# The short GDN sequences of a hybrid decoder step: all heads at once, states updated in place

### What does this kernel compute?

```python
def step(S, inp):                      # C = 64 for the prompt, 4 for a short sequence
    u_c, w_c, q_c, k_c, attn_c, gt = inp
    v_new = u_c - jnp.einsum('bhcd,bhde->bhce', w_c, S)
    o = jnp.einsum('bhcd,bhde->bhce', q_c, S) + jnp.einsum('bhcs,bhse->bhce', attn_c, v_new)
    S = S * gt[..., None, None] + jnp.einsum('bhcd,bhce->bhde', k_c, v_new)
    return S, o
#   u, w: solutions of (I + strict lower part of (beta k) k^T * decay) x = beta v, beta k exp(g)
# then: o = rms_norm(o, o_norm) * silu(z); y = o @ gdn_w_out
```

### Which lines change?

The fifth chunk and the head-by-head step are replaced. Of the short tokens, decays, scores and the powers for the inverse are made between the products of the last two prompt chunks; the inverse of a block of four tokens is I - N + N^2 - N^3. All 64 states are loaded into 8 buffers of 512 KB, five in the space of the raw weights and three in space of the prompt's inverse. Keys and queries of all heads are then multiplied with the states, with the tokens as the stationary operand and the states as the moving one, heads 0 to 3 in one half of the output rows and heads 4 to 7 in the other, summed over the sequences in PSUM. One product pair per head gives solved values and one the outputs. The keys are spread over the sequences instead of the values, and the new states are written over the old ones and stored. The squares of the output norm begin before the states are changed, and their sums stand between the products of the changes. The first four weight units of `gdn_out` are no longer loaded before the short step.

```diff
+        at = [region + 12288]
+        SF = [place("mF0", [P, 4, NB * 2 * NS], F32, at)]
+        S0g = {6: place("mS6", [P, NB, P], F32, at)}
+        KQt = place("mAR", [P, HG, 2 * NS], F32, at)
+        assert at[0] <= region + 26624
+        at = [region + 26624]
+        RZ = place("mRZ", [P, 4, P], F32, at)
+        EGb = place("mEG", [P, HG, NS], F32, at)
+        small = [place(f"ms{i}", [P, 4, NS], F32, at) for i in range(2)]
+        at = [region + 38912]
+        SF.append(place("mF1", [P, 4, NB * 2 * NS], F32, at))
+        S0g[3] = place("mS3", [P, NB, P], F32, at)
+        VZ = place("mVZ", [P, HG, 2 * NS], F32, at)
+        assert at[0] <= region + 53248
+        S0g[7] = place("mS7", [P, NB, P], F32, [region])
+        at = [raw_at]
+        for hh in (0, 4, 1, 5, 2):
+            S0g[hh] = place(f"mS{hh}", [P, NB, P], F32, at)
+        rsc = place("mrs", [P, 3, 4], F32, at)
+        MB8 = place("mMB", [P, 4, NB], F32, at)
+        NKQ = place("mNKQ", [P, 4, 2, NS], F32, at)
+        small.append(place("ms2", [P, 4, NS], F32, at))
+        assert at[0] <= raw_at + 4 * KTO * P * 4
+        at = [tb_at + 3 * T * 4]
+        small += [place(f"ms{3 + n}", [P, 4, NS], F32, at) for n in range(4)]
...
-            for c in (NCH - 2, NCH - 1):
-                read_state(c)
-                new_state(c)
-                outputs(c)
+            a, b = NCH - 2, NCH - 1
+            read_state(a)
+            sample_scores_pe(pe)
+            new_state(a)
+            sample_keys_pe(pe)
+            outputs(a)
+            read_state(b)
+            sample_square_pe(pe)
+            new_state(b)
+            sample_cube_pe(pe)
+            outputs(b)
...
+            sample_first_act(act)
...
+            decayed(NCH - 2)
+            sample_fill_pool(pool)
+            decayed(NCH - 1)
...
+            corrected(NCH - 2)
+            sample_rows_dve(dve)
+            state(NCH - 2)
+            sample_masks_dve(dve)
+            corrected(NCH - 1)
+            sample_square_dve(dve)
+            state(NCH - 1)
+            sample_keys_dve(dve)
...
+        ORDER = (0, 4, 1, 5, 2, 6, 3, 7)
+        SCALE_ACT = (4, 5, 6)
+        SCALE_POOL = (0, 1, 2, 3, 7)
+        HALVES = (slice(0, 64), slice(64, P))
+        ROWS = (slice(0, NS), slice(64, 64 + NS))
+        ONES = (slice(NS, 64), slice(64 + NS, P))
...
+        def sample_scores_pe(pe):
+            pe.wait_ge(S["wt_cp"], NCH)
+            pe.wait_ge(S["u_cp"], NCH)
+            for hh in range(HG):
+                mm = pe.matmul(ps[:, 0, NS * hh:NS * hh + NS], gs["g"][0:NS, NCH, hh:hh + 1].broadcast_to([NS, P]),
+                               M["cum4"][0:NS, 0:NS], start=True, stop=True)
+            mm.then_inc(S["m_pe"], 1)
+            for i, n in enumerate(("gc", "beta", "egd")):
+                for r in (*ROWS, *ONES):
+                    mm = pe.matmul(ps[r, 1, HG * i:HG * i + HG], M["ident"][0:NS, 0:NS], gs[n][0:NS, NCH, :], start=True, stop=True)
+            mm.then_inc(S["m_pe"], 1)
+            pe.wait_ge(S["m_act"], ACT_STEP["q"])
+            for hh in range(HG):
+                mm = pe.matmul(ps[HALVES[hh // 4], 2, 64 * (hh % 4):64 * (hh % 4) + 64], KQt[:, hh, :], KQt[:, hh, :], start=True, stop=True)
+            mm.then_inc(S["m_pe"], 1)
+        def sample_keys_pe(pe):
+            for hh in range(HG):
+                mm = pe.matmul(ps[HALVES[hh // 4], 3, P * (hh % 4):P * (hh % 4) + P], KQt[:, hh, :], M["ident"], start=True, stop=True)
+            mm.then_inc(S["m_pe"], 1)
+        def rows_product(pe, bank_, cols, n, st, mv):
+            for h2 in range(4):
+                for rows in ROWS:
+                    mm = pe.matmul(ps[rows, bank_, cols + n * h2:cols + n * h2 + n], st[rows, h2, :], mv[rows, h2, :], start=True, stop=True)
+            mm.then_inc(S["m_pe"], 1)
+        def sample_square_pe(pe):
+            pe.wait_ge(S["m_dve"], DVE_STEP["nt"])
+            rows_product(pe, 4, 0, NS, NT, Nn)
+        def sample_cube_pe(pe):
+            pe.wait_ge(S["m_dve"], DVE_STEP["y"])
+            rows_product(pe, 4, 4 * NS, NS, NT, Yy)
+        def sample_pe(pe):
+            pe.wait_ge(S["m_act"], ACT_STEP["v"])
+            pe.wait_ge(S["m_fill"], 5)
+            pe.wait_ge(S["m_dve"], DVE_STEP["am"])
+            def out(hh):
+                return ps[HALVES[hh // 4], 5, P * (hh % 4):P * (hh % 4) + P]
+            for h2 in range(4):
+                two = (h2, 4 + h2)
+                for hh in two:
+                    states_in(pe, hh)
+                    pe.matmul(out(hh), VZ[:, hh, :], M["ident"], start=True, stop=False)
+                for b in range(NB):
+                    for hh in two:
+                        mm = pe.matmul(out(hh), window(hh, b), S0g[hh][:, b, :], start=False, stop=(b == NB - 1))
+                        if b == NB - 1:
+                            mm.then_inc(S["wq_mm"], 1)
+            pe.wait_ge(S["m_dve"], DVE_STEP["l"])
+            pe.wait_ge(S["m_act"], ACT_STEP["rz"])
+            rows_product(pe, 1, 0, P, Ll, RZ)
+            pe.wait_ge(S["m_act"], ACT_STEP["z"])
+            pe.wait_ge(S["m_dve"], DVE_STEP["z"])
+            for h2 in range(4):
+                for hp in range(2):
+                    mm = pe.matmul(ps[:, 4 * hp, NS * h2:NS * h2 + NS], RZ[HALVES[hp], h2, :], GQ[HALVES[hp], h2, :], start=True, stop=True)
+            mm.then_inc(S["m_pe"], 1)
+            pe.wait_ge(S["m_act"], ACT_STEP["o"])
+            pe.wait_ge(S["o_cp"], NCH + 1)
+            for i in range(HG):
+                change_pe(pe, i)
+                if i > 1:
+                    onorm_sum(pe, i - 2)
+        def change_at(i):
+            return (6, 2, 0)[i % 3]
+        def change_pe(pe, i):
+            hh = ORDER[i]
+            rows = ROWS[hh // 4]
+            if i > 2:
+                pe.wait_ge(S["sts_up"], i - 2)
+            for b in range(NB):
+                mm = pe.matmul(ps[:, change_at(i) + b // 4, P * (b % 4):P * (b % 4) + P], KDm[hh % 4][rows, b, :], RZ[rows, hh % 4, :],
+                               start=True, stop=True)
+            mm.then_inc(S["kvs_mm"], 1)
...
+        def sample_first_act(act):
+            act.wait_ge(C["f7_mm"], NCH)
+            act.wait_ge(S["u_mm"], NCH)
+            act.activation(KQt[:, :, 0:NS], s_row(1), ACT.Copy).then_inc(S["m_act"], 1)
+            act.activation(KQt[:, :, NS:2 * NS], s_row(0), ACT.Copy).then_inc(S["m_act"], 1)
+            act.activation(VZ[:, :, 0:NS], s_row(2), ACT.Copy, scale=-1.0).then_inc(S["m_act"], 1)
...
+        def sample_act(act):
+            def scaled(hh):
+                act.wait_ge(S["wq_mm"], ORDER.index(hh) + 1)
+                for b in range(NB):
+                    e = act.activation(S0g[hh][:, b, :], S0g[hh][:, b, :], ACT.Copy, scale=EGb[:, hh, TS * b + TS - 1:TS * b + TS])
+                e.then_inc(S["m_scale_a"], 1)
+            for hh in SCALE_ACT[0:2]:
+                scaled(hh)
+            act.wait_ge(S["wq_mm"], HG)
+            act.activation(RZ[:, :, :], blk(5, 0, P), ACT.Copy).then_inc(S["m_act"], 1)
+            act.wait_ge(S["m_pe"], PE_STEP["z"])
+            act.activation(RZ[ROWS[0], :, :], blk(1, 0, P)[ROWS[0]], ACT.Copy).then_inc(S["m_act"], 1)
+            act.wait_ge(S["m_pe"], PE_STEP["o"])
+            for hp in range(2):
+                act.activation(whole(ot)[:, 4 * hp:4 * hp + 4, TP:T], blk(4 * hp, 0, NS), ACT.Copy).then_inc(S["m_act"], 1)
+            scaled(SCALE_ACT[2])
...
+            dve.wait_ge(S["m_pe"], PE_STEP["scores"])
+            scores = blk(2, 0, 64)
+            dve.tensor_tensor(Nn[:, :, :], NKQ[:, :, 1, :], scores[:, :, 0:NS], ALU.mult).then_inc(d, 1)
...
+            dve.transpose(NT[:, :, :].rearrange("p h t -> p (h t)"), Nn[:, :, :].rearrange("p h t -> p (h t)")).then_inc(d, 1)
...
+        def sample_square_dve(dve):
+            dve.wait_ge(S["m_pe"], PE_STEP["square"])
+            for r in ROWS:
+                dve.tensor_tensor(Yy[r, :, :], Nn[r, :, :], blk(4, 0, NS)[r], ALU.subtract).then_inc(S["m_dve"], 1)
+        def sample_keys_dve(dve):
+            d = S["m_dve"]
+            dve.wait_ge(S["m_pe"], PE_STEP["cube"])
+            dve.wait_ge(d, DVE_STEP["diff"])
+            for r in ROWS:
+                dve.tensor_tensor(Ll[r, :, :], IN[r, :, :], blk(4, 4 * NS, NS)[r], ALU.add).then_inc(d, 1)
+            dve.wait_ge(d, DVE_STEP["mb"])
+            for h2 in range(4):
+                dve.wait_ge(S["o_mm"], NCH - 1 if h2 < 2 else NCH)
+                k = ps[:, 3, P * h2:P * h2 + P].unsqueeze(1).broadcast_to([P, NB, P])
+                dve.tensor_tensor(KDm[h2][:, :, :], k, over(MB8[:, h2, :], P), ALU.mult).then_inc(d, 1)
+        def sample_dve(dve):
+            dve.wait_ge(S["m_pe"], PE_STEP["z"])
+            dve.tensor_copy(RZ[ROWS[1], :, :], blk(1, 0, P)[ROWS[1]]).then_inc(S["m_dve"], 1)
+            for i, hh in enumerate(ORDER):
+                if hh in SCALE_ACT:
+                    dve.wait_ge(S["m_scale_a"], SCALE_ACT.index(hh) + 1)
```

(194 more changed lines are left out.)

192 lines of the change are left out of this document (15 added, 177 removed).

### What did one profiled run look like?

How to read it: one execution, slowest core, us unless ns; L and a number is a source line. 1 busy time by engine, 2 the same in 40 slices (tenths; PEclk the granted TensorE clock), 3 DMA queues, 4 the chain that set the end, 5 groups by cost and what they waited for, 6 DMA issues and landing times.

```text
span 2928.3 us, 60596 instructions
## 1 busy us (share of the span) xinstructions
PE 2693.1 (92%) x26449; PEld 2559.0 (87%) x26449; DVE 1150.6 (39%) x1414; ACT 870.7 (30%) x1195; POOL 1018.4 (35%) x475
## 2 busy tenths in 40 slices
PE   7999999997888899999999999889778888999997
PEld 7999989985874789999899999889567857899997
DVE  3333127826524443331333321451464555433312
ACT  4222233332321332222322222343533322422221
POOL 3444333424411324443334443233033412344432
PEclk9999999998986899999999999899879999999998
DMA  3222221220002222222222222122000021222321
GB/s 143 86 86 99 90 81 59 86 70 1 2 23 101 65 67 90 88 95 89 67 74 90 88 96 84 51 80 69 34 2 4 4 70 58 66 87 87 99 88 50
DMA packets 53581, 202.72 MB, mean 69 GB/s; under 512 B 6320, under 2 KB 6448, under 8 KB 53424
## 3 DMA queue, kind: packets, MB, share of 16 engines
q1 hardware_dynamic: 53424, 200.35, 20.5%
HBM read 190.65 MB, written 9.67 MB: 68 GB/s over the span
## 4 chain that ended last, share of the span: by engine, by line
PE 84%; DVE 7%; issue 6%; ACT 1%; POOL 1%; DMA 1%; SPq 0%; POOLq 0%; DVEq 0%; ACTq 0%
PE ps L334 22%; PE ps L332 22%; PE ps L333 22%; PE ps L350 2%; PE ps L351 2%; PE ps L352 2%; PE ps L2224 1%; PE ps L2216 1%; PE ps L388 1%; PE ps L633 1%; PE ps L2172 1%; PE ps L2167 1%; PE ps L1537 1%; DVE sFM L2394 1%; PE ps L638 1%
## 5 line engine op out<-in xcount | busy, mean ns | idle before, releaser
L302 POOL TENSOR_TENSOR wlo<-raw,whi 128x1024 fp32r<-128x1024 f32 (+1 forms) x269 | 719.3, 2674 | 1245.1 <-ACT whi L277 1245.1
L332 PE MATMUL ps<-xh,whi 128*128 128x272 f32 x3664 | 1059.8, 289 | 19.2 <-POOL wlo L302 18.4
L334 PE MATMUL ps<-xh,wlo 128*128 128x272 f32 x3664 | 1063.7, 290 | 0.0
L333 PE MATMUL ps<-xl,whi 128*128 128x272 f32 x3664 | 1056.1, 288 | 0.0
L332 PEld LDWEIGHTS ps<-xh,whi 128*128 128x128 f32 x3664 | 692.5, 189 | 25.4 <-POOL wlo L302 16.5
L333 PEld LDWEIGHTS ps<-xl,whi 128*128 128x128 f32 x3664 | 693.4, 189 | 0.0
L334 PEld LDWEIGHTS ps<-xh,wlo 128*128 128x128 f32 x3664 | 691.2, 189 | 0.0
L277 ACT ACTIVATE whi<-raw 128x1024 fp32r<-128x1024 f32 (+1 forms) x269 | 305.8, 1137 | 1154.5 <-PE ps L334 1134.6
L334 PE MATMUL ps<-mh,wlo 128*128 128x272 f32 x1408 | 406.1, 288 | 0.0
L333 PE MATMUL ps<-ml,whi 128*128 128x272 f32 x1408 | 405.4, 288 | 0.0
L332 PE MATMUL ps<-mh,whi 128*128 128x272 f32 x1408 | 405.0, 288 | 0.0
(11 more groups left out here) (460 smaller groups left out, 3244.1 us busy)
## 6 DMA issues: line engine op xcount, KB each, us to landing
raw<-w SPq DMA_DIRECT2D x253, 512.0 KB, 3.5
raw<-w SPq DMA_DIRECT2D x64, 704.0 KB, 4.1
h<-xT SPq DMA_DIRECT2D x4, 544.0 KB, 9.2
yT<-h SPq DMA_DIRECT2D x4, 544.0 KB, 2.7
Sst<-state_gdn SPq DMA_DIRECT2D x4, 512.0 KB, 3.6
SG<-state_gdn SPq DMA_DIRECT2D x4, 512.0 KB, 3.5
gdn_s_s<-gG SPq DMA_DIRECT2D x4, 512.0 KB, 2.7
gdn_s_s<-gT SPq DMA_DIRECT2D x4, 512.0 KB, 2.6
```

What stands on the lines that cost most here:

```text
L302: pool.tensor_tensor(wlo[two][:, 0:kt * P], raw[slot][:, 0:kt * P], whi[two][:, 0:kt * P].bitcast(F32), ALU.subtract).then_inc(w_lo, 1)
L332: pe.matmul(o, wh, hi[:, r, :], start=(start and k == 0), stop=False)
L333: pe.matmul(o, wh, lo[:, r, :], start=False, stop=False)
L334: mm = pe.matmul(o, wl, hi[:, r, :], start=False, stop=(stop and k == kt - 1))
```

### How fast was the old version?

| | |
|---|---|
| measured, median of 3 (lowest to highest) | 2925.96 us (2919.52 to 2931.86) |
| profiled execution, its own time | 2930.13 us |
| its span in the trace | 2928.3 us |
| mean granted clock of TensorE | 0.953 |
| TensorE matmul busy | 2693.1 us (92%) |
| VectorE, ScalarE, GpSimd busy | 1150.6, 870.7, 1018.4 us |
| chain of waits, share on TensorE | 84% |

### What happened to the run time?

Change in run time: -1.2%.

The changed kernel takes 2889.84 us (median of 4, 2888.47 to 2891.16), the kernel before 2926.72 us (median of 4) beside it. The ratio is 0.9876 with a 95% interval of 0.9854 to 0.9898: faster by 36 us by the ratio (30 to 43). The profiled execution took 2891.16 us, its span is 2889.4 us, 38.9 us shorter than before.

A forecast was written before the change was run, and what follows sets the result against it. TensorE was taken to bound the kernel, but not the short-sequence step. The step's terms summed to 60 us instead of 101.5, 42 us less; with 2 us off for new waits, 40 us less: 2886 us, range 2874 to 2904.

The forecast's parts named there:

- The bottleneck: Whole kernel: TensorE bounds it, except in the short-sequence step, where eight heads run one behind another through four engines.
- The path: Short-sequence step: all 101.5 us lie on the path, no output projection starts before it; later projection weight loads cost nothing.
- The sum: From the last prompt state to the reciprocal of the output norm: 60 us instead of 101.5, so 42 us less.
- solve and root: Short-sequence step: values, solve and outputs with their copies 6 us; square root and its table 2.5 us.
- the longer tail: Prompt's tail: scores, inverse and key copies move there, where TensorE is idle 8 of 23 us; 4 us more.
- Reads, 18 us for 72 products: Reading the states in the short-sequence step: 72 products at 0.26 us each at full clock, 18 us.
- State changes, 16 us for 64 products: Changing the states after the solved values and outputs: 64 products on TensorE, 16 us.
- strongest rival: Reads and changes run at clock 0.50: 42 us become 84, tail stretches 10 us, about 8 us lost, 2934 us; no separate chance.
- The norm's sums, 8 us: Sums of the output norm on TensorE: 8 us, all but two of them between the state changes.
- early states: Short-sequence step: the states are in SBUF early.
- the other engines: Beside TensorE's run: ScalarE, GpSimd and VectorE scale and add the states at under 2 us each.

### Why was the prediction right, and which of its sizes were not?

- **The forecast.** 2886 us, 40 us less than before; the kernel took 2889.8 us, 37 us less.
- **What set the time.** The main cause of the 38.5 us by which the output norm's reciprocal starts earlier is less work and fewer stages in series on TensorE's path through the short sequences. TensorE's busy time from the end of the prompt's outputs to the reciprocal fell from 82.2 to 52.3 us, its idle time from 14.2 to 3.0 us, and the prompt's tail ends 2.6 us later. By stage there are three shares. 18.6 us were won from the first state read to the reciprocal (73.9 to 55.3 us). 12.5 us came from a shorter score and inverse stage (22.5 to 10.0 us when it stays in series). About 6 us came from placing that stage in the prompt's last gaps. The last us is within the shift from trace to trace. With the states as the stationary operand again and little else changed, the part behind the first read took 76.8 us, as long as the old head-by-head step, and the kernel 2913.0 us instead of 2889.8. So the operand order of the reads carries the first share. Some 10 us of that share are the granted clock, an estimate: 8 old reads took 1.95 us at a clock of 1.00, and all 64 took 25.4 us in the old kernel.
- **The bottleneck: wrong.** The prediction opened with TensorE bounding the kernel but not this step, and described a chain of heads through four engines. TensorE was busy 65.7 of the 73.9 us of the old head-by-head step, at a clock of 0.62, and 16.5 of the 22.5 us of the old fifth chunk. The waits that went are 11 us; the larger part of the gain is work of TensorE that went, or ran at a higher clock.
- **The path.** The prediction put the whole short step on the path that sets the end and nothing of the change behind the reciprocal. That held: the reciprocal starts 38.5 us earlier, the span is 38.9 us shorter. The weights of the output projection, now loaded later, cost nothing: TensorE waits 7.8 us for the first unit's split in both kernels.
- **The sum.** It said 60 us from the last prompt state to the reciprocal; 60.3 us were measured. That it fits so closely is luck. Some 17 us too much stood in it (reads 10, the tail 4, solve and root 1.5 to 2 each), and 18 us too little (changes and sums). The 4 us for the longer tail did not belong in it at all, as the tail lies ahead of the last prompt state.
- **Reads, 18 us for 72 products: too much.** 7.9 us were measured. It took the 0.26 us of a full 128x128 product. Each of these fills half of the output rows, and neighbours in opposite halves overlap. With the heads' reads one behind the other instead, the 64 products that read states took 12.1 us, against 7.7 side by side. The Trainium skill, page "TensorE: Matmul & The Clock Gate", section "Part 3: Packing small matmuls — row/col tiling", says that products in different column tiles of the array run at the same time. The traces agree: 0.12 us each side by side against 0.19 us apart.
- **State changes, 16 us for 64 products: too little.** 27.3 us, since the granted clock was 0.51 there, the lower of its two levels (1.2 GHz). The prediction's strongest rival, that the clock would not stay up in reads and changes, came true for the changes and not for the reads. With products over all 128 rows in the same places, which gives wrong states, the clock came back to 1.00, the changes took 17.5 us and the kernel 2874.3 us.
- **The norm's sums, 8 us: too little.** 15.5 us. That they cost the same wherever they are put was the wrong step: among the changes they run at the changes' clock, and they keep neighbouring heads' changes from overlapping. With all sums behind the changes the kernel took 2880.0 us, 10 us less.
- **The tail, early states and the other engines.** The tail was put at 4 us more and took 3.4. That the states are there in time was right; with the fetch begun only at the last prompt state TensorE waited 6.2 us and the kernel took 2897.2 us. Scaling a head's states was put under 2 us on each engine. ScalarE took 2.4 us and GpSimd 1.9, and TensorE waited for neither in the changes.

### What carries over to other kernels?

When small products stand in series, count which operand streams: 64 reads with the states streaming past 64 stationary columns took 7.7 us, the reads with 8 columns streaming past the states 25.2 us. By estimate some 10 us of the difference came from the clock, which fell under them, and the slow clock was passed on to what came behind. A stage that keeps TensorE busy at the lower clock is no place to hide other products of TensorE; look at the granted clock of the stretch before filling it. And look at the terms when a sum comes out right: here 17 us too much and 18 us too little were in it. Before calling a step a chain of waits, add up how long the busiest engine works in it: here it was 66 of 74 us.

### What did the runs show of the hardware that wasn't expected?

- The granted clock can fall with no wait ahead of it. With the states stationary and 8 columns streaming, TensorE's last wait ended at 851.3 us; the clock was 1.00 until 858 us, 0.73 in the next microsecond and 0.50 from then on.
- The clock can also stay low under steady work. With the state changes over 32 rows it was 0.51 while TensorE was busy 38.6 of 39.4 us. With products over 128 rows in the same places it fell within a microsecond of the same point, behind the waits of the solve, but was back at 1.00 from 871 us on. Whether the rows or the values in them make the difference is not shown.
- The Trainium skill, "TensorE: Matmul & The Clock Gate", section "HAM oscillation — how this bites in real kernels", describes the fall as following idle gaps of TensorE. The fall behind the solve has waits ahead of it (2.3 of 4.5 us busy); the fall under the 8 streaming columns has none, and there the measurement decides.
- Products in different row strips overlap across the boundary of two heads. A head's 8 changes took 3.78 us between two sums and 2.73 us beside their neighbours, both at 0.50: the next head's first product starts while the last ones of the head before still run.
- Two products with 64 output rows each overlap when they alternate between the halves, but only to 0.12 from 0.19 us, not to half.
